# Starting the guest projection two pairs later inside a mixture of experts, with four guest turns in six of its pairs

### What does this kernel compute?

```python
def moe_ffn(h, router_w, router_b, w_mlp1, b_mlp1, w_mlp2, b_mlp2):    # first block
    ...
    def expert_step(acc, params):
        u = xt @ w1 + b1                        # 1024 -> 2048
        a = glu * jax.nn.sigmoid(SWIGLU_ALPHA * glu) * (lin + 1)
        out = a @ w2 + b2                       # 1024 -> 1024
        return acc + gate_e[:, None] * out.astype(jnp.float32), None
...
def token_mixers(u, uc, w_in, ...):             # second block; uc is the modulated context
    ... = jnp.split(u @ w_in, IN_SPLITS, axis=-1)
    ... = jnp.split(uc @ w_in, IN_SPLITS, axis=-1)     # the guest: layer 0's context half
```

### What was edited?

The same 45 guest turns are spread otherwise. Before, every one of the 15 written-out pairs has three, behind its turns 3, 7 and 13. Now pairs 0 and 1 have none, pairs 2 to 14 have the three, and pairs 6 to 11 have one more, behind turn 10. Behind pair 11 both kernels have made 36 guest turns, and from there they go alike.

```diff
-GUEST_TURNS = (3, 7, 13)
+GUEST_TURNS, GUEST_FROM, GUEST_MORE = (3, 7, 13), 2, [TURNS * i + 10 for i in range(6, 12)]
...
         for turn in range(TURNS * ROUNDS):
             next(rounds, None)
-            if turn % TURNS in GUEST_TURNS:
+            if turn >= GUEST_FROM * TURNS and turn % TURNS in GUEST_TURNS or turn in GUEST_MORE:
                 next(guest, None)
```

### What does the profiler show before the change?

The page is one execution under the profiler, slowest core; times in us unless marked ns, Lnnn a source line. Parts: engine busy times, 40 slices in busy tenths (PEclk is TensorE's granted clock), DMA queues, the critical chain, the costliest instruction groups (busy, mean ns, idle before and its releaser), DMA issues. The chain is left out here.

```text
span 2380.5 us, 32660 instructions
## 1 busy us (share of the span) xinstructions
PE 2248.7 (94%) x13332; PEld 1427.9 (60%) x13332; DVE 957.3 (40%) x1734; ACT 660.2 (28%) x1062; POOL 114.8 (5%) x136
## 2 busy tenths in 40 slices
PE   7999999999999999999989988999999999889998
PEld 4866444434344444444447554778888878458997
DVE  3355322221122222221236665654344454666664
ACT  3343211101111111111033544342222253454433
POOL 0100000000000000000000041200000110111001
PEclk9999999999999999999999998999999999999999
DMA  9577899999999999999995444232332324445652
GB/s 348 143 289 277 340 394 418 420 419 419 421 419 420 419 418 421 419 421 418 421 360 193 142 142 145 78 97 74 112 106 68 118 79 147 150 153 142 179 180 85
DMA packets 229492, 619.68 MB, mean 260 GB/s; under 512 B 12096, under 2 KB 156480, under 8 KB 170848
## 3 DMA queue, kind: packets, MB, share of 16 engines
q1 hardware_dynamic: 229344, 617.60, 68.6%
HBM read 614.41 MB, written 1.05 MB: 259 GB/s over the span
## 5 line engine op out<-in xcount | busy, mean ns | idle before, releaser
L2242 PE MATMUL banks<-ring,moe_x 128*64 128x512 f32 (+1 forms) x1248 | 222.5, 595 | 27.1 <-DMA ring<-in_w_mlp 26.9
L2879 PE MATMUL banks<-ff_xhi,ff_whi 128*128 128x512 f32 (+1 forms) x704 | 238.0, 338 | 7.9 <-DVE ff_xlo L2775 7.3
L2879 PE MATMUL banks<-ff_xlo,ff_whi 128*128 128x512 f32 (+1 forms) x704 | 236.9, 336 | 0.0
L2879 PE MATMUL banks<-ff_xhi,ff_wlo 128*128 128x512 f32 (+1 forms) x704 | 236.9, 336 | 0.0
L2242 PE MATMUL banks<-moe_ring,moe_x 128*64 128x512 f32 (+1 forms) x1280 | 227.7, 595 | 1.2 <-DMA moe_ring<-in_w_mlp 1.2
L577 DVE TENSOR_TENSOR ff_wlo<-ring,ff_whi 128x2048 fp32r<-128x2048 f32 (+2 forms) x72 | 152.1, 2112 | 97.2 <-ACT ff_whi L568 94.8
L2486 DVE SCALAR_TENSOR_TENSOR res<-banks,mod,res 128x256 f32<-128x256 f32 x136 | 59.5, 479 | 302.8 <-PE banks L2263 292.6
L2242 PEld LDWEIGHTS banks<-ring,moe_x 128*64 128x64 f32 (+1 forms) x1248 | 71.0, 126 | 169.0 <-issue 168.7
L568 ACT CAST ff_whi<-ring 128x2048 fp32r<-128x2048 f32 (+2 forms) x72 | 126.8, 1761 | 124.8 <-PE banks L2911 118.3
L2242 PEld LDWEIGHTS banks<-moe_ring,moe_x 128*64 128x64 f32 (+1 forms) x1280 | 69.2, 126 | 147.8 <-issue 147.0
L2879 PEld LDWEIGHTS banks<-ff_xhi,ff_whi 128*128 128x128 f32 x704 | 133.7, 190 | 25.3 <-DVE ff_xlo L2775 7.9
(11 more groups left out here) (483 smaller groups left out, 3752.3 us busy)
## 6 DMA issues: line engine op xcount, KB each, us to landing
moe_ring<-in_w_mlp SPq DMA_DIRECT2D x190, 1024.0 KB, 11.3
ring<-in_w_mlp SPq DMA_DIRECT2D x188, 1024.0 KB, 13.4
ring<-in_w_ada SPq DMA_DIRECT2D x64, 1024.0 KB, 5.0
ring<-in_w_ffn_in SPq DMA_DIRECT2D x88, 512.0 KB, 5.1
ring<-in_w_in SPq DMA_DIRECT2D x60, 512.0 KB, 5.0
ring<-in_w_out SPq DMA_DIRECT2D x24, 512.0 KB, 4.5
ring<-in_w_ffn_out SPq DMA_DIRECT2D x32, 384.0 KB, 3.2
moe_ring<-in_vecs SPq DMA_DIRECT2D x21, 512.0 KB, 15.5
```

The lines of the kernel that those rows point to most:

```text
L2242: mm = nc.tensor.matmul(u_bank[o][c:c + n_cols, :], x[:, kk, c:c + n_cols], piece(i, 2 * kk + m)[:, 512 * o:512 * o + 512], start=False, s ...
L2879: mm = nc.tensor.matmul(bank[:, 0:width], w[:, k, :], xp[:, k, :], start=(k == 0 and term == 0), stop=(k == KC - 1 and term == 2))
```

### How long did it take before?

| what | value |
|---|---|
| time, median of 3 runs | 2382.97 us |
| the profiled execution's own time | 2382.32 us |
| its span | 2380.5 us |
| TensorE busy | 2248.7 us (94%) |
| VectorE busy | 957.3 us (40%) |
| ScalarE busy | 660.2 us (28%) |
| DMA, hardware queue | 617.60 MB, 68.6% of 16 engines |

### What was predicted before the run?

The prediction took nearly all of the mixture to be bound by the weight stream. A loss of 2.5 us less a gain of 1.5 us made +1 us, so 2384 us, with a range of 2379 to 2389 us.

### Did it help?

Run time stayed within half a per cent, up by 0.2%.

The changed kernel takes 2388.41 us (median of 20 runs, 2383.0 to 2392.55) against 2382.94 us (20 runs, 2379.35 to 2388.24) for the kernel before, a ratio of 1.002 with a 95% interval of 1.0012 to 1.0027. It is slower by about 5.5 us: 0.23% between the medians, just past the 0.2% that the prediction called no difference, and just at it by the ratio.

What follows compares the result with a forecast made beforehand.

Steps and rivals of the forecast that it cites:

- That the mixture is bound by the stream: Mixture, 360 to 1200 us: DMA engines full at 420 GB/s; it ends earlier only if more bytes move before that.
- A loss of 2.5 us from two guest loads moved out of free bandwidth: Guest loads at 270.6 and 286.7 us move into the full stretch: 2 x 0.524 MB at 420 GB/s, 2.5 us lost.
- A gain of 1.5 us from expert loads that go out earlier: At about 308 us, a guest chunk removed from TensorE lets expert loads go out 1.5 us earlier: 1.5 us gained.
- the case for a faster kernel: Start of the mixture: TensorE alone leaves the stream unsaturated; four chunks fewer give up to 6 us, 2377 us; chance 0.12.
- Six more turns stay hidden in the middle: Middle six pairs: six turns add 9 us to TensorE, which has about 13 us idle there; hidden, if narrowly.
- The case for a slower kernel: Extra turns' burst of loads or ScalarE's copies make TensorE miss the ring: 9 us exposed, 2392 us; chance 0.11.

Runs made afterwards that it cites:

- the one with half of each part: Against the kernel before, the guest begins with pair 1 and only pairs 6 to 8 have a fourth turn; 2385.40 us, ratio 1.0012.

### Why the prediction held within its range and missed two of its terms

The time forecast was 2384 us in a range of 2379 to 2389; the median is 2388.41 us, inside by 0.6 us. No difference (within 0.2%) was given 77%, slower 11%; with a ratio of 1.002, and medians 0.23% apart, the outcome sits between the two. The forecast change was +1 us and the measured one +5.5 us. Both missed terms erred to the same side, and the width of the range took them up.

**The outcome has two causes in the mixture, and both end in the weight stream standing still.** First, the guest's first two loads left the start, where the stream had room: the rate over the first 85 us of the mixture fell from 349 to 335 GB/s, 2.8 us. Second, two more chunk groups of the guest (runs of chunks that are summed into one bank of PSUM, the memory for TensorE's products) came to begin at moments at which ScalarE is late with emptying their bank. TensorE waited 1.56 and 2.02 us more for it, beside one wait of 2.75 us that the kernel before has too, and over about pairs 6 to 11 the stream fell from 420 to 417 GB/s, 2.7 us. Each was taken away by itself, in single traces: the loads put back alone took the mixture from 966.7 to 963.2 us, the group starts moved alone to 963.5 us. With both the mixture took 962.3 us (962.0 before the change) and the kernel 2383.37 us, a ratio of 1.0000 (0.999 to 1.001). The two single gains, 3.5 and 3.2 us, add up to more than the 4.4 us of both, so the size of each is known to about a microsecond or two only.

**That the mixture is bound by the stream: right.** The mixture grew by 4.7 us and the stream's lost time, from the two GB/s figures, is 5.5 us before rounding; the kernel before and both kernels with moved group starts have 420 GB/s in the middle. The Trainium skill, page "DMA: Bandwidth & Descriptors", section "Bandwidth", has 425 GB/s measured for a single load of 16 MB on one core; this trace's 420, from loads of 1 MB in a row, comes near it.

**A loss of 2.5 us from two guest loads moved out of free bandwidth: right.** Measured 2.8 us in the stream. In the mixture's length it was 3.5 us with the loads alone put back (median from 2388.41 to 2384.74 us), but 1.2 us with the group starts moved: 963.5 us with late loads against 962.3 with early ones.

**A gain of 1.5 us from expert loads that go out earlier, as TensorE has no guest products in pairs 0 and 1: wrong, it was nothing.** With products late and loads early, the first 85 us moved 349 GB/s, exactly as before. The products left TensorE only from 307 us on, and the room in the stream lay mainly ahead of that; the 2.9 us counted as unused behind 300 us could not be had for more than a rounding error. The same run answers the case for a faster kernel, up to 6 us from TensorE's lighter start.

**Six more turns stay hidden in the middle, since TensorE's 9 us fit into its 13 us of idle time: right as a sum of work, wrong as a forecast.** With the start left in pair 0, the six added turns behind turn 10 of pairs 6 to 11 took 2382.86 us, no more than before. What was missing is that the change renumbers the guest's turns up to pair 11, and so decides at which turn of a pair each chunk group starts. Behind turns 10 and 13 ScalarE first has its own copies of the mixture to make, and the guest's first product of a group must wait for the copy behind those. Budgets of busy time can't show this; the one such wait of the kernel before, 2.75 us at L1868, stands in its list of waits. With a start in pair 0 and the group starts put onto turns 10, 13 and 13, the waits of 1.56, 2.02 and 2.75 us returned, the middle fell to 416 GB/s, the mixture took 966.2 us and the kernel 2385.68 us (ratio 1.0010, 1.0000 to 1.0020).

**The case for a slower kernel named ScalarE's copies, and mispriced them.** It had them make TensorE miss the ring, with all 9 us of the added turns exposed, 2392 us. What came is 2.7 us of lost stream behind a few waits of 1.6 to 2.8 us; the turns themselves stayed hidden.

**How much of the middle's loss is the wait and how much the clock is open.** In the changed kernel the stream lost 1.3 us behind the wait of 1.56 us, 0.4 us behind the one of 2.02, and 1.1 us behind the one of 2.75, behind which the granted clock fell to 0.66; the kernel before, with the same 2.75 us and its clock at 1.00, lost nothing there. A kernel that starts one pair late, with the added turn in pairs 6 to 8 only, had an added wait of 2.27 us without a fall, and 419 GB/s in the middle. No run took the falls away and left the waits.

**The clock was no term of the sum.** The mean granted clock over all runs is 0.9871 to 0.9878 for before and the kernels whose middle was clean, 0.9842 to 0.9862 for every kernel with a bank wait added or moved there except the one with half of each part (0.9870). Over 35 runs of the kernel before, spans go from 2376.8 us at 0.990 to 2385.2 and 2386.9 us at 0.984; a straight line through all of them gives 1.3 us for a thousandth. By that, an estimate of 1.5 us of the changed kernel's 5.5 us would go with its clock, but it is not shown, and it must not be added to the two causes: about 5 us at 0.66 behind one wait already lower the mean over 2389 us by 0.0007 of the 0.0011 that it fell, and what such a fall costs inside the mixture is part of the stream's loss above.

### What carries over to other kernels?

Where a stage is bound by its stream, ask of every load that a change moves whether the stream had room where it was: 1 MB moved from a start with room into a full stretch cost about its transfer time (2.5 us; 1.2 to 3.5 in the traces), while engine work taken out of the same start returned nothing. When the turns of an interleaved second thread are redistributed, count where each of its buffer handovers comes to stand, not only how much work each stretch gets: six added turns in two different sets of pairs gave a mixture of 961.4 or of 966.2 us. And a single wait for a bank in the profile before points at the handovers to look at.

### What did the runs show of the hardware?

The same wait does not always cost the same. The kernel before and the changed one both stop for 2.75 us at the same group start in pair 11. Before, the clock stays at 1.00:

```profile
985.00:990.00 5.00, 2.25 (x10) 1.47 (x9) 0.69 (x1) 2.77 (x6) 0.00 (x0) 1.00 1.02 426
990.00:995.00 5.00, 5.00 (x22) 1.70 (x22) 0.00 (x0) 0.41 (x1) 0.00 (x0) 1.00 1.02 424
```

After, it falls behind the wait, and the guest's matmuls come to follow each other at 0.43 us (991.01, 991.44, 991.87) where they did at 0.23 us; that is the lower level, 1.2 in place of 2.4 GHz, for part of the window:

```profile
985.00:990.00 5.00, 2.70 (x14) 0.67 (x10) 0.64 (x1) 2.26 (x5) 0.00 (x0) 1.00 1.01 419
990.00:995.00 5.00, 4.55 (x10) 2.87 (x10) 0.06 (x1) 0.92 (x2) 0.00 (x0) 0.66 1.02 424
```

The changed kernel has one more guest turn in pair 11, ahead of this stop. That isn't the reason: the kernel that starts one pair late has the turns of the kernel before in pair 11 and the same 2.75 us, and its clock fell too:

```profile
987.00:992.00 5.00, 5.00 (x12) 2.90 (x14) 0.00 (x0) 0.62 (x1) 0.00 (x0) 0.66 1.01 419
```

All traces with such waits together, the clock over the 5 us and the stream over the 60 us from the end of each wait:

| wait for a bank, us | traces | clock stayed at 1.00 | clock fell to 0.66 to 0.68 | GB/s without a fall | GB/s with a fall |
|---|---|---|---|---|---|
| 1.56 | 3 | 3 | 0 | 410 to 415 | |
| 2.02 or 2.03 | 6 | 2 | 4 | 417 to 419 | 404 to 409 |
| 2.27 | 1 | 1 | 0 | 418 | |
| 2.75 or 2.76 | 7 | 1 | 6 | 420 | 410 to 420 |

So the length of a stop alone doesn't decide whether the clock falls. Waits of 2.0 to 2.8 us without a fall cost the stream at most 0.4 us (417 against 420 GB/s over 60 us), those with a fall up to 2.3 us (404), and the shortest wait, which comes behind turn 10 and not 13, 0.7 to 1.4 us without any fall. The Trainium skill, page "TensorE: Matmul & The Clock Gate", section "What's actually happening", says that the clock's monitor runs free of the kernel and that the same kernel gets different numbers of slow matmuls from run to run. That one trace in seven stays at 1.00 behind the same 2.75 us agrees with it, though these are single executions of different kernels and do not show the reason. Over many runs the time goes with the clock: the 20 runs of the changed kernel lie between 2383.0 us at a mean clock of 0.989 and 2392.55 us at 0.983.
